# RG-LRU branch of a hybrid decoder layer: quarter-sequence tiles with a four-stage software pipeline

**Trace summary.** How to read it: one execution, slowest core, us unless ns; L and a number is a source line. 1 busy time by engine, 2 the same in 40 slices (tenths; PEclk the granted TensorE clock), 3 DMA queues, 4 the chain that set the end, 5 groups by cost and what they waited for, 6 DMA issues and landing times.

```text
span 2750.3 us, 26121 instructions; the slowest of 8 cores (2727.3 to 2750.3 us)
## 1 busy us (share of the span) xinstructions
PE 2011.4 (73%) x8717; PEld 897.0 (33%) x8717; DVE 834.0 (30%) x1539; ACT 750.3 (27%) x1550; POOL 384.4 (14%) x409
## 2 busy tenths in 40 slices
PE   2599999965444455757576688768489699999993
PEld 2244444421112112323232233323234244444442
DVE  1313233144444462323233111112412413132333
ACT  1310100125776723333335111110333410101014
POOL 0000000000222233333333221210000000000000
PEclk9699999986777776878787888878799799999995
DMA  8013212151111033020200422343321203032103
GB/s 191 1 25 46 39 20 39 20 146 11 12 16 12 4 31 31 5 28 6 26 1 1 46 24 23 31 139 52 71 45 24 46 1 56 14 58 39 20 1 123
DMA packets 120852, 104.49 MB, mean 38 GB/s; under 512 B 78496, under 2 KB 103184, under 8 KB 118672
## 3 DMA queue, kind: packets, MB, share of 16 engines
q0 software_dynamic: 112880, 66.59, 18.4%
q1 hardware_dynamic: 7840, 36.24, 3.6%
HBM read 152.63 MB, written 16.78 MB: 62 GB/s over the span
## 4 chain that ended last, share of the span: by engine, by line
PE 68%; ACT 12%; DVE 6%; issue 6%; DMA 6%; POOL 2%; DVEq 0%; ACTq 0%; POOLq 0%; SPq 0%
PE bank L437 22%; PE bank L463 11%; PE bank L1191 10%; PE bank L817 4%; PE bank L1039 4%; PE bank L1004 3%; PE bank L698 2%; ACT R L372 2%; PE bank L1224 2%; PE bank L623 2%; DMA ring<-w_in 2%; PE bank L379 2%; PE bank L853 1%; DVE R L508 1%; DMA R<-x 1%
## 5 line engine op out<-in xcount | busy, mean ns | idle before, releaser
L437 PE MATMUL bank<-R,ring 128*128 128x512 bf16 x2816 | 614.4, 382 | 14.3 <-DVE R L391 14.3
L437 PEld LDWEIGHTS bank<-R,ring 128*128 128x128 bf16 x2816 | 276.6, 98 | 351.8 <-issue 23.0
L463 PE MATMUL bank<-R,ring 128*128 128x512 bf16 x1408 | 311.9, 385 | 24.6 <-DVE R L446 24.6
L1191 PE MATMUL bank<-R,ring 128*128 128x512 bf16 x1024 | 262.2, 425 | 60.9 <-DVE R L1201 31.2
L443 ACT ACTIVATE R<-bank 128x512 f32<-128x512 f32 x176 | 90.8, 603 | 750.4 <-PE bank L437 750.4
L446 DVE TENSOR_TENSOR R<-bank,R 128x512 bf16<-128x512 f32 x176 | 109.3, 684 | 510.4 <-PE bank L437 510.4
L468 DVE SCALAR_TENSOR_TENSOR R<-bank,R 128x512 f32<-128x512 f32 x256 | 159.0, 684 | 177.0 <-PE bank L463 177.0
L463 PEld LDWEIGHTS bank<-R,ring 128*128 128x128 bf16 x1408 | 138.9, 99 | 197.6 <-issue 37.5
L1191 PEld LDWEIGHTS bank<-R,ring 128*128 128x128 bf16 x1024 | 108.3, 107 | 214.5 <-issue 119.5
L1039 PE MATMUL bank<-ring,R 128*128 128x512 bf16 x512 | 166.5, 485 | 4.2 <-DVE R L1015 4.2
L289 POOL DMA_DIRECT2D ring<-ffn_w x24 | 21.0, 874 | 1040.9 <-PE bank L437 614.5
(11 more groups left out here) (190 smaller groups left out, 2024.9 us busy)
## 6 DMA issues: line engine op xcount, KB each, us to landing
ring<-ffn_w POOLq DMA_DIRECT2D x12, 1536.0 KB, 12.6
ring<-ffn_w POOLq DMA_DIRECT2D x12, 1280.0 KB, 9.8
R<-x SPq DMA_DIRECT2D x16, 512.0 KB
park<-R SPq DMA_DIRECT2D x8, 1024.0 KB
R<-park SPq DMA_DIRECT2D x8, 1024.0 KB
out<-R SPq DMA_DIRECT2D x16, 512.0 KB
ring<-w_in POOLq DMA_DIRECT2D x24, 256.0 KB, 4.5
ring<-w_in POOLq DMA_DIRECT2D x8, 512.0 KB, 6.1
```

The source lines that it names most:

```text
L437: ins = e.matmul(banks[bb[tb]][:, :], wtile[:, k, m * 128:(m + 1) * 128], hT[(k, tb)].ap, start=(k == 0), stop=(k == KC - 1))
L463: ins = e.matmul(banks[bb[tb]][:, :], w2t[:, m, oc * 128:(oc + 1) * 128], hid[(m, tb)].ap, start=(m == 0), stop=(m == G - 1))
L1191: ins = e.matmul(banks[bb[tb]][:, :], wt_[:, k, :], rhs_list(k, tb), start=(k == 0), stop=(k == KC - 1))
```

**Starting point.**

- time, median of 3 runs: 2758.57 us (2758.2 to 2761.76)
- profiled execution, own time: 2751.81 us
- its span, slowest of 8 cores: 2750.3 us
- busy share of the span: PE, DVE, ACT, POOL: 73%, 30%, 27%, 14%
- chain that ended last: PE, ACT, DVE: 68%, 12%, 6%
- RG-LRU branch, first gate matmul to last: 656.7 to 965.4 us

**Computes.**

```python
u = h @ w_in[l]                              # h: (B, S, 1024), S = 2048
x_lru, g_lru = u[..., o4:o5], u[..., o5:]    # 1024 channels each
...
xc = causal_depthwise_conv(x_lru, conv_w, conv_b)      # 4 taps along S
# rg_lru(xc):
r = sigmoid(einsum('bsgi,gij->bsgj', xb, w_r) + b_r)   # xb: xc in 8 blocks of 128 channels
i = sigmoid(einsum('bsgi,gij->bsgj', xb, w_i) + b_i)
log_a = -8.0 * r * softplus(-lam)
a = exp(log_a)
mult = sqrt(-expm1(2.0 * log_a))
hl = scan over S of  hl = a * hl + mult * (i * xc)
y_lru = (hl * gelu(g_lru)) @ w_lru_o
```

**Change tried.** The halves become quarters of 512 positions (32 tiles, four sets of buffers), and the four parts become stages `S0` to `S3`. At each step of the loop the stages of four consecutive tiles are added, the oldest tile first. The two projections of a tile are one group of matmuls, and so are its two gates; the copy of the conv's edge moves from ScalarE to VectorE, and the scan's carry is copied after each of the first three quarters. `TB`, the width of a matmul, is 512 before and after. The operations of a tile are otherwise the same ones, on 512 columns.

```diff
-        TH = T // 2
-        SET = 27 * 1024
+        NQ = 4
+        TH = T // NQ
+        SET = 14 * 1024
...
-        def A(u):
-            cc, hf = divmod(u, 2)
...
-            for r in range(2):
-                bb = [nextbank() for _ in range(2)]
...
-                    for k in range(KC):
-                        for j in range(2):
-                            ins = e.matmul(banks[bb[j]][:, :], wl_t[:, k, r, :], hT[(k, tbs[j])].ap,
-                                           start=(k == 0), stop=(k == KC - 1))
...
-            if hf == 1:
-                x0 = sets[0]["xl"]
-                P.add("act", lambda e, x0=x0, xl=xl: e.activation(xl.ap[:, 0:3], x0.ap[:, TH:TH + 3], AF.Copy),
+        def S0(u):
+            cc, q = divmod(u, NQ)
...
+            bb = [nextbank(), nextbank()]
+
+            def mm(e, bb=bb, wl_t=wl_t, q=q):
+                ins = None
+                for r in range(2):
                     for k in range(KC):
...
+                        ins = e.matmul(banks[bb[r]][:, :], wl_t[:, k, r, :], hT[(k, q)].ap,
+                                       start=(k == 0), stop=(k == KC - 1))
+                return ins
+            P.add("pe", mm, reads=hrd + [wl_h], writes=[hbk[i] for i in bb])
+            P.add("dve", lambda e, bb=bb, xl=xl: e.tensor_copy(xl.ap[:, 3:3 + TH], banks[bb[0]][:, :]),
+                  reads=[hbk[bb[0]]], writes=xl.hs)
+            P.add("act", lambda e, bb=bb, gg=gg: e.activation(gg.ap, banks[bb[1]][:, :], AF.Gelu),
+                  reads=[hbk[bb[1]]], writes=gg.hs)
+            if q > 0:
+                x0 = sets[q - 1]["xl"]
+                P.add("dve", lambda e, x0=x0, xl=xl: e.tensor_copy(xl.ap[:, 0:3], x0.ap[:, TH:TH + 3]),
                       reads=x0.hs, writes=xl.hs)
...
-        def A2(u):
-            cc, hf = divmod(u, 2)
...
+        def S1(u):
+            cc, q = divmod(u, NQ)
...
             P.add("act", lambda e, xc=xc, xcb=xcb: e.activation(xcb.ap, xc.ap, AF.Copy), reads=xc.hs, writes=xcb.hs)
...
+            bb = [nextbank(), nextbank()]
+
+            def mmg(e, bb=bb, cc=cc, xcb=xcb):
+                ins = None
+                for gi in range(2):
+                    ins = e.matmul(banks[bb[gi]][:, :], wgate[:, gi * 1024 + cc * 128:gi * 1024 + (cc + 1) * 128],
+                                   xcb.ap, start=True, stop=True)
+                return ins
+            P.add("pe", mmg, reads=xcb.hs + [h_wgate], writes=[hbk[i] for i in bb])
+            P.add("act", lambda e, bb=bb, ra=ra, cc=cc: e.activation(ra.ap, banks[bb[0]][:, :], AF.Sigmoid, bias=pcol("b_rgate", cc)),
+                  reads=[hbk[bb[0]], h_pc], writes=ra.hs)
+            P.add("act", lambda e, bb=bb, ii=ii, cc=cc: e.activation(ii.ap, banks[bb[1]][:, :], AF.Sigmoid, bias=pcol("b_igate", cc)),
+                  reads=[hbk[bb[1]], h_pc], writes=ii.hs)
+
+        def S2(u):
+            cc, q = divmod(u, NQ)
...
-        def Bb(u):
-            cc, hf = divmod(u, 2)
...
+        def S3(u):
+            cc, q = divmod(u, NQ)
...
+            if q + 1 < NQ:
+                P.add("dve", lambda e: e.tensor_copy(small[:, 24:25], hl.ap[:, TH - 1:TH]), reads=hl.hs, writes=[hcar])
...
-        NU = 2 * KC
-        A(0)
-        A2(0)
-        for u in range(NU):
-            if u + 1 < NU:
-                A(u + 1)
-            Bk_(u)
-            if u + 1 < NU:
-                A2(u + 1)
-            Bb(u)
+        NU = NQ * KC
+        stages = [S0, S1, S2, S3]
+        for step in range(NU + 3):
+            for si in (3, 2, 1, 0):
+                u = step - si
+                if 0 <= u < NU:
+                    stages[si](u)
```

More of the change, by code:

```diff
@@ L779, in mk @@
             d = {}
[L780 to L787, removed]
+            d["xl"] = R3.view(o, F32, 516)
+            d["xc"] = R3.view(o + 3 * 1024, F32, TH)
+            d["hl"] = R3.view(o + 3 * 1024, F32, TH)
+            d["ra"] = R3.view(o + 5 * 1024, F32, TH)
+            d["ii"] = R3.view(o + 7 * 1024, F32, TH)
+            d["tt"] = R3.view(o + 9 * 1024, F32, TH)
+            d["gg"] = R3.view(o + 11 * 1024, F32, TH)
+            d["xcb"] = R3.view(o + 13 * 1024, BF16, TH)
             return d
-        sets = [mk(0), mk(1)]
+        sets = [mk(s) for s in range(NQ)]
         hcar = H("lru_carry")
@@ L796, in lru_branch @@
         tiles = {0: ltile(0)}
-        def A(u):
-            cc, hf = divmod(u, 2)
-            S = sets[hf]
-            xl, xc, ra, ii, gg, xcb = S["xl"], S["xc"], S["ra"], S["ii"], S["gg"], S["xcb"]
+        def S0(u):
+            cc, q = divmod(u, NQ)
+            S = sets[q]
+            xl, xc, gg = S["xl"], S["xc"], S["gg"]
             wl_t, wl_h = tiles[cc]
-            if hf == 0 and cc + 1 < KC:
+            if q == 0 and cc + 1 < KC:
                 tiles[cc + 1] = ltile(cc + 1)
-            tbs = [2 * hf, 2 * hf + 1]
@@ L806, in A @@
             hrd = []
             for k in range(KC):
-                for tb in tbs:
-                    hrd += hT[(k, tb)].hs
-            for r in range(2):
-                bb = [nextbank() for _ in range(2)]
-                def mm(e, bb=bb, r=r, wl_t=wl_t, tbs=tbs):
-                    ins = None
-                    for k in range(KC):
-                        for j in range(2):
-                            ins = e.matmul(banks[bb[j]][:, :], wl_t[:, k, r, :], hT[(k, tbs[j])].ap,
-                                           start=(k == 0), stop=(k == KC - 1))
[L819 to L829, removed]
@@ L830, in A @@
-            if hf == 1:
-                x0 = sets[0]["xl"]
-                P.add("act", lambda e, x0=x0, xl=xl: e.activation(xl.ap[:, 0:3], x0.ap[:, TH:TH + 3], AF.Copy),
+                hrd += hT[(k, q)].hs
+            bb = [nextbank(), nextbank()]
+            def mm(e, bb=bb, wl_t=wl_t, q=q):
+                ins = None
+                for r in range(2):
+                    for k in range(KC):
+                        ins = e.matmul(banks[bb[r]][:, :], wl_t[:, k, r, :], hT[(k, q)].ap,
+                                       start=(k == 0), stop=(k == KC - 1))
+                return ins
@@ L840, in A @@
                     reads=xl.hs + xc.hs + [h_pc], writes=xc.hs)
-        def A2(u):
-            cc, hf = divmod(u, 2)
-            S = sets[hf]
-            xl, xc, ra, ii, gg, xcb = S["xl"], S["xc"], S["ra"], S["ii"], S["gg"], S["xcb"]
+        def S1(u):
+            cc, q = divmod(u, NQ)
+            S = sets[q]
+            xc, ra, ii, xcb = S["xc"], S["ra"], S["ii"], S["xcb"]
             P.add("act", lambda e, xc=xc, xcb=xcb: e.activation(xcb.ap, xc.ap, AF.Copy), reads=xc.hs, writes=xcb.hs)
[L847 to L862, removed]
@@ L864, in Bk_ @@
-        def Bk_(u):
-            cc, hf = divmod(u, 2)
-            S = sets[hf]
-            xc, hl, ra, ii, tt_, gg = S["xc"], S["hl"], S["ra"], S["ii"], S["tt"], S["gg"]
+            bb = [nextbank(), nextbank()]
[5 more added lines that the diff above has]
+                return ins
@@ new lines, in S1 @@
+            P.add("pe", mmg, reads=xcb.hs + [h_wgate], writes=[hbk[i] for i in bb])
[5 more added lines that the diff above has]
+            cc, q = divmod(u, NQ)
+            S = sets[q]
+            xc, ra, ii, tt_ = S["xc"], S["ra"], S["ii"], S["tt"]
@@ L882, in Bb @@
                   reads=tt_.hs + ii.hs, writes=tt_.hs)
-            if hf == 0:
+            if q == 0:
                 P.add("dve", lambda e: e.tensor_tensor_scan(hl.ap, ra.ap, tt_.ap, 0.0, ALU.mult, ALU.add),
                       reads=ra.hs + tt_.hs + xc.hs, writes=hl.hs)
-                P.add("dve", lambda e: e.tensor_copy(small[:, 24:25], hl.ap[:, TH - 1:TH]), reads=hl.hs, writes=[hcar])
             else:
@@ L889, in Bb @@
                       reads=ra.hs + tt_.hs + xc.hs + [hcar], writes=hl.hs)
-            P.add("pool", lambda e: e.tensor_tensor(BT[cc].ap[:, hf * TH:(hf + 1) * TH], hl.ap, gg.ap, ALU.mult),
+            if q + 1 < NQ:
+                P.add("dve", lambda e: e.tensor_copy(small[:, 24:25], hl.ap[:, TH - 1:TH]), reads=hl.hs, writes=[hcar])
+            P.add("pool", lambda e: e.tensor_tensor(BT[cc].ap[:, q * TH:(q + 1) * TH], hl.ap, gg.ap, ALU.mult),
                   reads=hl.hs + gg.hs, writes=BT[cc].hs)
-        NU = 2 * KC
-        A(0)
-        A2(0)
-        for u in range(NU):
-            if u + 1 < NU:
-                A(u + 1)
-            Bk_(u)
-            if u + 1 < NU:
-                A2(u + 1)
-            Bb(u)
+        NU = NQ * KC
[5 more added lines that the diff above has]
+                    stages[si](u)
     def rope_tables():
```

**Estimate beforehand.** A ring of waits between TensorE and ScalarE was taken as the bound: 31 x 13.3 = 412 us instead of 309, less about 14 us at first tile and tail, written as about +85 us, hence 2842 us, range 2795 to 2890.

**Outcome.** Slower: a run takes 3.8% more time than it did.

The changed kernel takes 2862.9 us (median), the kernel before 2760.2 us beside it: 1.0379 times as long, 95% interval 1.0364 to 1.0393, or 103 us more.

The account below looks back on a forecast made before the run.

Parts of the forecast that it names:

- The ring stays: RG-LRU branch: the new order keeps the ring of waits between TensorE and ScalarE, with 32 rings instead of 16, half the columns each.
- ScalarE's part of a ring: ScalarE's share of one ring: 10.8 us falls to 7.7 us through six halved passes and one GELU less; two table loads stay.
- The third load: The sigmoids' table load of 1.28 us per tile: claimed to hide behind the projections, while the other two lie on the ring.
- TensorE's part: TensorE's 18 matmuls per ring: 5.6 us if each burst starts slowly, nine at 0.415 us and nine at 0.21 us.
- The sum: Whole branch: 31 rings of 13.3 us make 412 us instead of 309, first tile and tail lose 14; about +85 us.
- the shorter first tile and tail: Ends of the branch, outside first to last gates: claimed to lose about 14 us, an estimate.
- Were matmuls always fast, about +33 us: Alternative sum for the branch if TensorE's bursts had no slow start: about +33 us instead of +85; no separate chance given.
- About 2746 us if the queues overlap until only ScalarE's own work counts: Strongest way to end faster: ScalarE's work alone, an estimated 10 us a tile, gives 2746 us; chance of faster 0.04.

**Why the prediction was right.**

The forecast was 2842 us, slower by about 85; measured were 2862.9 us, slower by 103 (1.0379 times, interval 1.0364 to 1.0393). The main cause: the change doubles the number of times that TensorE and ScalarE go round one serial ring (gate matmuls, projections, GELU, conv start, Exp/Ln passes, cast, gate matmuls again), and half the columns take much more than half the time. 512 columns took 10.3 us of the ring before and 13.64 us after, and the stretch from the branch's first to last gate matmul went from 308.7 to 423.7 us.

**The ring stays: right.** The prediction read from the order of the adds that the new loop puts the projections behind the gates of the tile before, as the old one did. Quarter tiles in the old loop took 2859.5 us, the time of the four-stage loop, because both loops give TensorE and ScalarE the same instructions in the same order. When the projections alone were put ahead of the gates, the kernel fell to 2779.8 us, some 80 us less.

**ScalarE's part of a ring, forecast 7.7 us: right, 7.57 us measured.** It is the time in which TensorE idles, and was 10.8 us for twice the columns. Two table loads of 1.28 us (ScalarE loads the tables of another function, ahead of the GELU and ahead of the Exp passes) stand in it for each tile, whatever its size; for 16 more tiles that is 41 us. With TensorE held at the full clock by extra matmuls into a bank that nobody reads, taking the Exp passes' load away from all 32 tiles brought 36 to 38 us, 1.1 to 1.2 us a load; the GELU's load was not taken away at a held clock, so its price is an estimate from that of the other. A pass over 512 columns takes 0.61 us where 1024 take 1.04 us, and the six passes of the ring that were halved cost 1.6 us a pair of tiles more than before (by their mean durations), 26 us in all, an estimate from the rows that no run tested. The third load, the sigmoids', hides behind the projections as forecast: without it the time was 2861.5 us. ScalarE: Activation LUTs in the Trainium skill (What ACT_TABLE_LOAD costs) gives 1283 ns for a load, and a drain of some 1.38 us with it, 2.66 us for a switch. The traces agree on the 1283 ns, but not on the rest: the Exp passes' load begins 0.02 us after the conv start ends (784.94 and 784.96 us, core 7), the first Exp 1.30 us after the load begins, and this load cost no more than 1.2 us a tile, so no such drain is paid on this ring.

**TensorE's part, forecast 5.6 us: the term that was too small, 6.07 us measured.** The forecast had nine of the 18 matmuls of each burst at the lower clock; in the ring from 776.15 us on core 7 ten go at 0.43 us and eight at 0.22 us, while in a burst before (780.15 us, core 6) eight of 36 were slow. That is 1.2 and 2.4 GHz. The granted clock from first to last gates is 0.75; from 700 to 900 us it is 1.00 in the run with 33 extra matmuls a tile, which leave 0.56 us of idle time in the ring read. TensorE: Matmul & The Clock Gate in the Trainium skill (Wait — 56ns, not 53.3ns?) has 426.7 and 215.7 ns from start to start for 512 columns at the two levels. The traces agree (0.43 and 0.22 us). With the clock held up by extra matmuls in both kernels (33 a tile after, 48 a unit before) they take 2800.3 and 2729.7 us: 67 to 71 us of the loss are left, so 32 to 37 us are slow starts, matmuls at the lower clock.

**The sum.** The ring was forecast at 13.3 us and took 13.64 us, over 31 rings some 12 us more (423.7 us from first to last gates instead of 412), and the shorter first tile and tail saved about 9 us instead of the 14 that the forecast put down without a working. The forecast's own terms add up to 412 - 309 - 14 = 89 us, not to the 85 it wrote. With these 12 and 5 us the 89 become 106 us, the difference of the branch in the two profiles (455 against 349 us); the medians differ by 103.

**"Were matmuls always fast, about +33 us": near.** The changed kernel with 33 extra matmuls a tile, at a granted clock of 1.00, took 1.0160 times the time before, 44 us more. **"About 2746 us if the queues overlap until only ScalarE's own work counts": not in this order.** Even with projections ahead of the gates a tile took 11.1 us, since ScalarE still waits 1.2 us for the gates.

The parts are not free to be added one by one. With the GELU replaced by a plain copy, which takes its load alone away, the time was still 2866.0 us: TensorE's idle time in a ring fell from 7.57 to 6.82 us, but the projections went from 5.26 to 6.06 us at a granted clock of 0.62 instead of 0.75, and the ring stayed at 13.7 us. The split into about 41 us of loads, 26 us of passes and 32 to 37 us of slow starts (with a few us of hand-overs, and the shorter ends against it) is a split by these rows and the runs with a held clock, not one that each single removal reproduces. Why the clock rose later in the bursts of that run stays open.

**What to carry to other kernels.**

Before splitting a tile to pipeline it, write down each engine's queue in order: if the two engines that wait for each other keep their order, the new loop is the old one with more rounds, each of which pays the table loads, the fixed part of each pass and TensorE's slow start again. What breaks such a ring is to move the instruction that closes it, here the projections ahead of the gates. Price a cost on such a ring with the other side held at a fixed pace, and look whether it is on the ring at all: of three equal table loads one cost 1.1 to 1.2 us a tile with the clock held, the sigmoids' was free, and taking the GELU's away won nothing while the clock could move.

**What the runs showed of the hardware.**

- Slow matmuls (0.43 us for 512 columns instead of 0.22) came back after 2.5 us of idle time in most rings, not in all: in two rings in a row of the changed kernel with 24 extra matmuls a tile, both behind 2.51 us, 16 projections took 3.62 and then 4.87 us (granted clock 0.89 from 700 to 900 us). With 33 extra matmuls, behind 0.56 us, they took 3.62 us (granted clock 1.00).
- A table load did not run ahead of its pass: the load for the GELU began once the projections that the GELU reads were done (782.35 us), after ScalarE had idled 2.55 us, and 79.5 us in the 31 rings. This is why it stands on the ring.
- Extra matmuls with no use made the kernel before faster: 48 a unit into a bank that nobody reads brought it to 0.9916 of its time (0.9897 to 0.9936).
- Shortening the idle time by less than 1 us, by leaving out the GELU's table load, did not raise TensorE's clock, it fell: 0.62 granted with 6.82 us of idle time in a ring, 0.75 with 7.57 us.
